# Two-layer encoder on one core: part of the second sequence's first tile moved into the first sequence's tail, and the last tile's last column block into the first heads

## The diff under test

In `schedule`, the slots of the first sequence get new entries from 66 on: the norm, transposes, modulation and low part of tile 0 of sequence 1, its column blocks 0 and 1 in four halves (slots 81, 82, 84, 85), the norm and transposes of its tile 1, and the rounding of ring slot 2. They have buffers of their own (`tile_h`, `xh`). What is left ahead of sequence 1's first tile is blocks 2 and 3. In both sequences the last tile's block 3 is taken in four quarters in slots 0 to 3, into bank 7, and its twelve q and k transposes in slots 4 to 6, into bank 6; the gate entries move from slots 4 to 6 to 8 to 10. The last tile takes its blocks in the order 1, 2, 0, 3, where it was 2, 1, 0, 3. The ring's loads wait on work semaphores and no longer on `slot_free`, so that ring slots 2 and 3 are loaded again after `out_13` of the last tile; w_out's two loads wait for all sixteen blocks.

```diff
+NEXT = [(66, "next_norm_0"), (68, "next_turn_0"), (70, "next_mod_0"), (74, "next_lo_0"), (81, "next_00"), (82, "next_01"),
+        (83, "next_norm_1"), (84, "next_10"), (84, "next_hi_2"), (85, "next_11"), (86, "next_turn_1"), (86, "next_lo_2")]
 def chunks(i):
-    return (0, 1, 2, 3) if i == 0 else (2, 1, 0, 3)
+    return (0, 1, 2, 3) if i == 0 else (2, 1, 0, 3) if i < TILES - 1 else (1, 2, 0, 3)
+START = (("last_0",), ("last_1",), ("last_2",), ("last_3", "copy_3"), ("turn_2",), ("turned_2", "turn_0"), ("turned_0", "turn_1"),
+         ("turned_1",), ("gate_columns",), ("gate_rows",), ("gate_copy",))
-def schedule():
+def schedule(s=SEQS - 1):
     out = []
     for k in range(SLOTS):
         out.append(("slot", k // 16, k))
-        if 4 <= k <= 6:
-            out.append((("gate_columns", "gate_rows", "gate_copy")[k - 4], 0, k))
+        if k < len(START):
+            out += [(name, TILES - 1, k) for name in START[k]]
         for i in range(TILES):
             out += [(name, i, k) for at, name in AFTER if 16 * i + at == k]
+        if s + 1 < SEQS:
+            out += [(name, 0, k) for at, name in NEXT if at == k]
 ...
 # ring loads
+                        if s == 0:
+                            sp.wait_ge(ada_mm, 12 * layer + RING + n + 1)
+                        elif n < 2:
+                            sp.wait_ge(proj_done, PROJ * it)
+                        else:
+                            sp.wait_ge(side_full, len(SIDE) * (it - 1) + SIDE["out_13", TILES - 1])
                         load(n, w_in, layer, n)
 ...
+                    sp.wait_ge(proj_done, PROJ * (it + 1))
                     for n in range(2):
                         load(4 + n, w_out, layer, n)
 ...
 # ScalarE, in the slots
+                    if kind == "copy_3":
+                        copies_c(TILES - 1)
+                    if kind in ("turned_0", "turned_1", "turned_2"):
+                        turned_last(int(kind[-1]))
+                    if kind == "next_mod_0":
+                        normed(layer, s + 1, 0)
+                    if kind == "next_hi_2":
+                        act.wait_ge(side_full, len(SIDE) * it + SIDE["out_13", TILES - 1])
+                        in_high(layer, s + 1, 2)
 ...
 # VectorE, in the slots
+                    if kind == "next_norm_0":
+                        norm(layer, s + 1, 0)
+                    if kind == "next_norm_1":
+                        norm(layer, s + 1, 1)
+                    if kind == "next_lo_0":
+                        lower(layer, s + 1, 0)
+                    if kind == "next_lo_2":
+                        in_low(layer, s + 1, 2)
 ...
 # TensorE, ahead of the slots
-                turn_h(0)
+                if s == 0:
+                    turn_h(layer, s, 0)
+                    turn_h(layer, s, 1)
 ...
+                        if (s == 0 or i or ch >= 2) and (i, ch) != (TILES - 1, 3):
+                            project(layer, s, i, ch)
 ...
 # TensorE, in the slots
+                            if k == 2:
+                                pe.wait_ge(proj_read_v, 8 * (it + 1))
+                            if k == 8:
+                                pe.wait_ge(qk_copied, 12 * it + 10)
+                            if k == 16 * (TILES - 1):
+                                pe.wait_ge(qk_copied, 12 * (it + 1))
 ...
+                    if kind in ("last_0", "last_1", "last_2", "last_3"):
+                        project(layer, s, i, 3, 2 * int(kind[-1]), 2)
+                    if kind in ("turn_0", "turn_1", "turn_2"):
+                        turn_last(int(kind[-1]))
+                    if kind in ("next_turn_0", "next_turn_1"):
+                        turn_h(layer, s + 1, int(kind[-1]))
+                    if kind in ("next_00", "next_01", "next_10", "next_11"):
+                        project(layer, s + 1, 0, int(kind[5]), 4 * int(kind[6]), 4)
```

More of the change, by code:

```diff
@@ L65 @@
 SLOTS = 16 * (TILES - 1) + AFTER[-1][0] + 1
+NEXT = [(66, "next_norm_0"), (68, "next_turn_0"), (70, "next_mod_0"), (74, "next_lo_0"), (81, "next_00"), (82, "next_01"),
+        (83, "next_norm_1"), (84, "next_10"), (84, "next_hi_2"), (85, "next_11"), (86, "next_turn_1"), (86, "next_lo_2")]
 def chunks(i):
-    return (0, 1, 2, 3) if i == 0 else (2, 1, 0, 3)
+    return (0, 1, 2, 3) if i == 0 else (2, 1, 0, 3) if i < TILES - 1 else (1, 2, 0, 3)
+TURN_ORDER = (2, 0, 1)
 def projected(i, ch):
@@ L176, in trunk @@
                              ((2, place["pbuf"] + 4 * 1536), (3, place["pbuf"] + 4 * 2048)))]
+        hT_0 = nc.alloc_sbuf_tensor_at("hT_0", [P, KT, P], f32, offset=place["qT"])
+        h_hi_0 = rounded("h_hi_0", [P, KT, P], place["qT"] + 4096)
+        h_lo_0 = [rounded(f"h_lo_0{n}", [P, 4, P], place["qT"] + 8192 + 2048 * n) for n in range(2)]
+        h_lo_3 = [rounded(f"h_lo_3{n}", [P, 4, P], place["hT0"] + 2048 * n) for n in range(2)]
+        tile_h = [hT_0, hT[1], hT[0], hT[1]]
+        tile_hi = [h_hi_0, h_hi[1], h_hi[0], h_hi[1]]
+        tile_lo = [h_lo_0, h_lo[1], h_lo[0], h_lo_3]
+        xh = [pbuf[:, 0:2, :].rearrange("p a b -> p (a b)"), nat[:, 0:D], xn[:, :], xn[:, :]]
         ring_r = [rounded(f"ring_r{j}", [P, KT, 512], place[f"ring{j}"]) for j in range(RING)]
@@ L194, in trunk @@
         slot_loaded = [sem(f"slot_loaded{j}") for j in range(RING)]
-        slot_free = [sem(f"slot_free{j}") for j in range(RING)]
         c_turned = sem("c_turned")
@@ L275, in _, with load @@
             gate_v, up_v, down_v = (w.rearrange("l e n p c -> (l e) n p c") for w in (w_gate, w_up, w_down))
[L277 to L284, removed]
+            def load(j, src, at, n):
                 sp.dma_start(ring[j][:, :, :].rearrange("p k f -> p (k f)"), src[at:at + 1, n, :, :].rearrange("o p c -> (o p) c"))\
@@ L290, in _ @@
                     j = n % RING
-                    load(j, w_ada, layer, n, PIECES * EXPERTS * (layer - 1) + PIECES * (EXPERTS - 1) + LAST_PIECE[j]
-                         if layer and n < RING else None)
-                    uses[j] += 1
+                    if n >= RING:
+                        sp.wait_ge(ada_mm, 12 * layer + n - RING + 1)
+                    elif layer:
+                        sp.wait_ge(piece_done, PIECES * (EXPERTS * layer - 1) + LAST_PIECE[j])
+                    load(j, w_ada, layer, n)
                 for s in range(SEQS):
+                    it = layer * SEQS + s
                     for n in range(MIX_CHUNKS):
+                        if s == 0:
[4 more added lines that the diff above has]
+                            sp.wait_ge(side_full, len(SIDE) * (it - 1) + SIDE["out_13", TILES - 1])
                         load(n, w_in, layer, n)
-                        uses[n] += 1
-                    it = layer * SEQS + s
                     if it:
@@ L312, in _ @@
                     for j, (w, n) in enumerate([(gate_v, 0), (up_v, 0), (gate_v, 1), (up_v, 1), (down_v, 0), (down_v, 1)]):
-                        load(j, w, q, n, PIECES * (q - 1) + LAST_PIECE[j] if e else None)
+                        if e:
+                            sp.wait_ge(piece_done, PIECES * (q - 1) + LAST_PIECE[j])
+                        elif j == 2:
+                            sp.wait_ge(side_full, len(SIDE) * it + SIDE["out_13", TILES - 1])
+                        load(j, w, q, n)
             for t in range(SEQS * TILES):
@@ L351, in attend @@
                 for i in range(TILES + 2):
-                    if i < TILES:
+                    if (2 if s else 0) <= i < TILES:
                         powers(0, 1)
@@ L355, in attend @@
                         powers(0, 6)
-                for kind, i, k in schedule():
-                    if kind == "heads_a":
+                for kind, i, k in schedule(s):
+                    if kind in ("heads_a", "next_norm_0", "next_norm_1"):
                         powers(0, 1)
@@ L430, in spread_gate, with normed @@
                 act.activation(gate[:, 512:1024], bank[bank0 + 1][:, :], ACT.Copy).then_inc(gate_ready, 1)
+            def normed(layer, s, i):
+                it = layer * SEQS + s
+                if i >= 2:
+                    act.wait_ge(proj_done, PROJ * it + 4 * (i - 1))
+                elif i and it:
+                    act.wait_ge(side_free, len(SIDE) * it)
+                for k in range(KT):
+                    if k % 4 == 0:
+                        act.wait_ge(h_turned, 8 * it + 2 * i + k // 4 + 1)
+                    ins = act.activation(tile_h[i][:, k, :], bank[k // 4][:, (k % 4) * P:(k % 4 + 1) * P],
+                                         ACT.Identity, scale=mods[:, M_SC1 + k, s:s + 1],
+                                         bias=mods[:, M_SH1 + k, s:s + 1])
+                    if k % 4 == 3:
+                        ins.then_inc(h_ready, 1)
+                for half in range(2):
+                    act.wait_ge(h_ready, 8 * it + 2 * i + half + 1)
+                    part_h = slice(4 * half, 4 * half + 4)
```

(167 more changed lines are left out.)

1 line of the change is left out of this document (removed).

## The program it belongs to

```python
mod = silu(c) @ w_ada + b_ada                       # six vectors per sequence
hn = rmsnorm(x, g_mix) * (1 + sc1) + sh1
proj = hn @ w_in                                    # 1024 -> 2048 = four column blocks of 512
q, k, v for three head groups (A window, B dense, C neighbourhood): rotary, per-head norms
merged = concat(rmsnorm(o) per group)
x = x + gt1 * (merged @ w_out)
hn = rmsnorm(x, g_ffn) * (1 + sc2) + sh2            # then router, 16 experts, top 64 tokens each
```

## Where the time went without the edit

| what | value |
|---|---|
| time, median of 3 runs (lowest, highest) | 2674.6 us (2673.72, 2678.0) |
| the profiled execution's own time, its span | 2673.28 us, 2671.5 us |
| mean granted TensorE clock | 0.941 of full speed |
| busy: TensorE, VectorE, ScalarE | 2375.1 us (89%), 1671.4 us (63%), 1385.4 us (52%) |
| 382 to 420 us (end of sequence 0, start of sequence 1): TensorE busy, clock, DMA share | 24.32 of 38.00 us, 0.73, 0.51 |
| 1680 to 1720 us (the same place in layer 1) | 26.32 of 40.00 us, 0.70, 0.48 |
| 202 to 385 us (slots of sequence 0): TensorE busy, VectorE busy | 156.29 and 109.93 of 183.00 us |
| w_in slots issued at 396.2 and 396.6 us: time to land | 7.5 and 12.4 us |

### Profiler output for the unedited kernel

One profiled execution on the slowest core, in us unless ns is written; L12 is line 12 of the kernel. 1 busy time (PEld: TensorE's weight loads), 2 busy tenths in 40 slices (PEclk: granted clock), 3 DMA queues, 4 the chain that ended last, 5 costly groups with the idle time before them and its releaser, 6 DMA issues. The chain is left out here.

```text
span 2671.5 us, 31983 instructions
## 1 busy us (share of the span) xinstructions
PE 2375.1 (89%) x11570; PEld 1665.5 (62%) x11570; DVE 1671.4 (63%) x2838; ACT 1385.4 (52%) x2601; POOL 226.3 (8%) x198
## 2 busy tenths in 40 slices
PE   5898879989489999999979888798985999999993
PEld 2565656556367777777736566565653777777772
DVE  0547635475577777777625565437646777787875
ACT  0326514364267777777512453325424777777771
POOL 0000000000011011111000000000000110111101
PEclk8899979999689999999979999799986999999997
DMA  9402111300379999999990301203006999999994
GB/s 404 206 3 124 48 66 73 123 20 17 157 268 377 374 371 389 371 371 378 360 391 1 127 25 48 114 1 127 31 18 236 356 377 371 383 377 372 374 365 148
DMA packets 54282, 583.85 MB, mean 219 GB/s; under 512 B 6094, under 2 KB 6094, under 8 KB 22864
## 3 DMA queue, kind: packets, MB, share of 16 engines
q1 hardware_dynamic: 36288, 514.87, 47.1%
q0 software_dynamic: 14384, 54.36, 6.8%
q10 hardware_dynamic: 3456, 12.58, 1.3%
HBM read 544.04 MB, written 39.85 MB: 219 GB/s over the span
## 5 line engine op out<-in xcount | busy, mean ns | idle before, releaser
L925 DVE TENSOR_TENSOR ring_r<-ring,w_hi 128x1024 fp32r<-128x1024 f32 x640 | 742.8, 1218 | 46.5 <-ACT w_hi L572 46.5
L572 ACT ACTIVATE w_hi<-ring 128x1024 fp32r<-128x1024 f32 x640 | 616.1, 1046 | 0.0
L1285 PE MATMUL bank<-w_hi,x_lo 128*128 128x512 f32 x768 | 302.1, 393 | 0.0
L1275 PE MATMUL bank<-ring,hT 128*128 128x512 f32 x512 | 235.1, 603 | 3.5 <-issue 1.8
L1121 PE MATMUL bank<-ring,hT 128*128 128x512 f32 x512 | 228.9, 602 | 0.0
L516 ACT ACTIVATE pbuf<-pbuf,smin 128x256 f32<-128x256 f32 (+2 forms) x192 | 118.2, 615 | 192.4 <-DVE smin L771 191.9
L1296 PE MATMUL bank<-w_hi,hid_hi 128*128 128x512 f32 x512 | 206.9, 404 | 0.0
L1297 PE MATMUL bank<-ring_r,hid_hi 128*128 128x512 f32 x512 | 201.6, 394 | 0.0
L1298 PE MATMUL bank<-w_hi,hid_lo 128*128 128x512 f32 x512 | 201.1, 393 | 0.0
L585 ACT ACTIVATE hT<-bank,mods 128x64 f32<-128x64 f32 x512 | 158.3, 427 | 29.5 <-PE bank L1256 29.5
L1121 PEld LDWEIGHTS bank<-ring,hT 128*128 128x128 f32 x512 | 98.2, 195 | 112.9 <-issue 111.9
(11 more groups left out here) (180 smaller groups left out, 4080.6 us busy)
## 6 DMA issues: line engine op xcount, KB each, us to landing
ring<-in_w_gate SPq DMA_DIRECT2D x64, 2048.0 KB, 11.1
ring<-in_w_up SPq DMA_DIRECT2D x64, 2048.0 KB, 10.8
ring<-in_w_down SPq DMA_DIRECT2D x64, 2048.0 KB, 9.6
ring<-in_w_ada SPq DMA_DIRECT2D x24, 2048.0 KB, 23.2
ring<-in_w_in SPq DMA_DIRECT2D x16, 2048.0 KB, 23.3
ring<-in_w_out SPq DMA_DIRECT2D x8, 2048.0 KB, 10.5
residual<-X POOLq DMA_DIRECT2D x16, 512.0 KB, 3.0
normed<-xn POOLq DMA_DIRECT2D x16, 512.0 KB, 2.9
```

The lines of the kernel that those rows point to most:

```text
L572: act.activation(w_hi[at % HI][:, :, :], ring[j][:, kk:kk + 2, :], ACT.Copy).then_inc(hi_ready, 1)
L925: dve.tensor_tensor(ring_r[j][:, kk:kk + 2, :], ring[j][:, kk:kk + 2, :], full(w_hi[at % HI][:, :, :]), ALU.subtract).then_inc(lo_ready, 1)
L1275: ins = pe.matmul(out, hT[q % 2][:, k, :], ring[j][:, k, :], start=(k == 0), stop=False)
L1285: ins = pe.matmul(out, lo, high, start=False, stop=(k == KT - 1))
```

## Timing with the edit

Change in run time: -0.36%.

| | before | after |
|---|---|---|
| time, median of 12 runs each (lowest, highest) | 2677.37 us (2673.72, 2684.02) | 2667.18 us (2662.08, 2671.73) |
| ratio, 95% interval | | 0.9964 [0.9955, 0.9973] |
| the profiled execution's own time, its span | 2673.28, 2671.5 us | 2666.75, 2664.9 us |
| mean granted TensorE clock | 0.941 | 0.941 |

What follows compares the result with a forecast made beforehand. The prediction took TensorE to bound the kernel, with waits at the seam: 28 us for both layers' seams plus 4 us at the first heads made 32 us, 1 us held back, giving 2643.5 us, within 2632 to 2655 us.

Steps and rivals of the forecast that it cites:

- 4 us of gain: At the first heads: 1 us expected for each of four sequences, 4 us in all.
- The seam between the sequences is a serial chain: At the seam: TensorE idles about 13.7 us; blocks 0 and 1 (14.5 us) fill the waits, block 2 starts near 401 us.
- 15 us less per seam: At the seam: block 3 ends near 416.1 us instead of 431.19 us; less 1 us for transposes, 14 us per seam.
- Expert loads issued earlier bring nothing: Ahead of the experts: no gain from earlier loads, as the selection of tokens, not the loads, ends last.
- Scoring starts 9 us earlier: At the first heads: TensorE scores some 9 us before 516.67 us, but VectorE is in rope until about 512.5 us.
- a net gain of 1 us per sequence: At the first heads: 1 us left, as block 3's 5.6 us and 2 us of transposes still have to be done.
- The way to a slower kernel: w_out lands after slot 8 wants it, holding ScalarE up to 10 us per sequence; slot 2's rounding eats the seam's gain: 2682 us.

## Review

### Why the prediction was wrong

The forecast was 2643.5 us (2632 to 2655); the kernel took 2667.2 us. **The main cause is the placement of the last tile's block 3 and its transposes among the first head slots: it costs 8 to 13 us where 4 us of gain were forecast.** (Block 3 is the last of the four 512-column blocks of w_in; a slot is a step in which head units are scored.) With that part undone and the seam kept, the kernel took 2654.1 us, 13 us less; with that part alone it took 2684.4 us, 7.6 us more than the kernel before (2676.9 us beside them). With only two quarters of block 3 moved from slots 2 and 3 to slots 0 and 1, it took 2648.7 us. **The second cause, 10 us, is that weight loads issued earlier share the DMA engines with the last tile's stores**: with those loads held back the kernel took 2656.9 us.

Point by point:

- *The seam between the sequences is a serial chain, and blocks 0 and 1 fill it; block 2 starts about 18.6 us earlier, and block 3 must wait.* Right. From the end of sequence 0's last output projection (`out_13`) to block 2 it was 37.1 us and is 18.8 us; block 3 waited 3.6 us (4 us forecast).
- *15 us less per seam up to block 3's end.* A little too much. Block 3 ended 36.7 us behind `out_13`, where it was 48.6 us: 12 us. It started when the forecast had it (28.2 us behind `out_13`; 27.9 us forecast). What was at nothing in the sum is the lower clock, at which it ran for 6 us after TensorE's 3.6 us of idleness: 24 products in 8.5 us, where 5.6 us were counted. With the first-slots part undone, where that stretch fell on block 2 instead, block 3 ended 34.3 us behind `out_13`. VectorE's 7.7 us of waiting for a power that GpSimd held behind a store cost little against the forecast's times, but it kept the seam from being shorter still, as the kernel with the loads held back shows.
- *Expert loads issued earlier bring nothing, since the selection ends last.* This step failed, and it was the wrong question. They bring nothing, but they take: the selection needs the last `normed` store, which landed after 14.0 us instead of 2.9 us behind four 2 MB loads, and the selection became 1.7 and 3.0 us longer. Held back, the loads gave 2.3 and 3.0 us back there, and 2.5 and 2.6 us at the seams. The Trainium skill's page "DMA: Bandwidth & Descriptors", section "Issuing engines are not separate DMA queues", says that DMAs started by different engines run on the same 16 engines and interleave; the landing times here agree. The Trainium skill's page "PSUM — Partial Sum Buffer", section "Engine vs sequencer instructions", calls GpSimd's queue strict FIFO; the power held 7.4 us behind a wait for a store agrees.
- *Scoring starts 9 us earlier, but VectorE's rotary work keeps it from mattering.* Right: 9.2 us earlier, and the first minimum (the row minimum that opens the softmax) came 0.2 us behind the end of the rotary work. What was left of it at slot 2 is 4.7 us.
- *Half of block 3 and the transposes, 7.6 us of work in all, go among nearly full slots, and a net gain of 1 us per sequence remains.* This is the term that failed: half of the work, 3.8 us, was put among the full slots, and they became 7.4 us longer up to slot 20, against the 4.7 us won at slot 2. The two quarters in slots 2 and 3 delayed slot 4 by 3.6 us: by 2.1 us where the clock stayed full, and by the rest where, behind TensorE's 2.7 us of idleness, the first of the two ran at half the clock (0.63 us instead of 0.40 us a product). The other 3.8 us lie between slots 4 and 20 (4.1 us where the clock was full in both kernels: 27.2 and 31.3 us): the twelve transposes take some 1.9 us there, and waits of 1.25 and 1.10 us for ScalarE's copies stand between them, as they share one bank. This second half is read from the traces; no run moved the transposes by themselves. Seen from the end of block 0's products, slot 20 came 2.7 us later than in the kernel before, not 1 us earlier. With all four quarters in slots 0 and 1, inside the wait for VectorE, slot 4 again came 1.9 us behind slot 2, and slot 20 came 0.6 us earlier than in the kernel before. That kernel's median lies 5.4 us below the one with the whole part undone, but their intervals overlap, so a gain from the first slots is not shown.
- *The way to a slower kernel: w_out lands late and holds ScalarE up to 10 us in each sequence, and the seam's gain is eaten; 2682 us.* ScalarE waited 0.5 us for it in one of the four sequences; this was no cost. The 2682 us do not follow from these terms, which would give some 2715 us.

The two causes make up the distance to the forecast: 8 to 13 us lost and 4 us not gained in the first slots, and 10 us for the stores, are 22 to 27 us, and the kernel took 24 us more than forecast. No run had both causes removed, so what the seam is worth without them (33 us, if the measured costs add up) was not shown by itself.

### What to carry to other kernels

Before work is put into a chain of short dependent slots, find the one wait in it that is ended by another engine, and fill that one only. Beside it, work delays every slot behind it by most of its length and can bring waits of its own: 2.8 us of products delayed the next pair of slots by 2.1 us at the full clock, and 1.9 us of transposes came with 4.1 us of delay. When a change frees a buffer earlier, list what else is on the DMA engines at that moment: a large load issued a few us sooner can stand ahead of a small store that something waits for, and a load that has slack can be held until the store has landed, which here cost nothing and gave 10 us.

### What the runs showed of the hardware

A store of 512 KB that lands in 2.9 us with no load issued just ahead of it took 10.7 to 15.1 us behind 2 MB loads issued 2 to 5 us ahead of it, while the engines moved some 405 to 435 GB/s (at the seam of layer 0).

TensorE's clock fell to the lower level (0.50 and 0.52 of full speed) after waits of only 3.6 and 2.7 us, and the work behind them ran at it for 6.0 and 3.0 us. It does not fall each time: with the first-slots part alone, after the same wait of 2.75 us, two of the four sequences stayed at 1.00, and slot 4 came 4.0 us behind slot 2 instead of 5.5 and 6.7 us. With block 3 done inside the wait, the stretches from 497 to 510 us were all granted 1.00.
